# Second layer: two PSUM banks for scores and for transposed probabilities, a ring of ten slots, and work moved from GpSimd to ScalarE and VectorE

## The diff under test

The ring for this stage gets 10 slots (`long_ring`), with 10 for `lo` and 6 for `hi`; a `hi` slot is written again only once TensorE has used the block that it held. To make room, the tensor `biased` goes (scores plus bias are written into `probs`), and `bias` moves to a place used earlier by the keys' input, so its first load waits for the end of the keys' slab. Scores use banks 5 and 1, transposed probabilities banks 6 and 3, so score(u) and turn_probs(u) wait for the reader of u - 2 where they waited for the reader of u - 1. Of GpSimd's work only the roots (`root`) are left: the squares of keys and queries and the upper half of the output go to ScalarE; normalizing rows (a new step, two blocks after the end of the slab), lowering the sinks, normalizing the probabilities and the lower half of the output go to VectorE.

```diff
-    def __init__(self, nc, name, ring, blocks, depth, early=0):
+    def __init__(self, nc, name, ring, blocks, depth, early=0, hi_depth=None):
         self.nc, self.name, self.raw, self.blocks, self.depth, self.early = nc, name, ring, blocks, depth, early
+        self.hi_depth = hi_depth or depth
...
-        self.hi = sb(f"{self.name}_hi", [P, self.depth, size], F32R)
+        self.hi = sb(f"{self.name}_hi", [P, self.hi_depth, size], F32R)
...
-        return (x[:, n % self.depth, 0:self.size(n)] for x in (self.raw, self.hi, self.lo))
+        return (x[:, n % depth, 0:self.size(n)] for x, depth in ((self.raw, self.depth), (self.hi, self.hi_depth), (self.lo, self.depth)))
...
         act.wait_ge(self.loaded[n % self.depth], 16 * (n // self.depth + 1))
+        if self.hi_depth < self.depth and n >= self.hi_depth:
+            act.wait_ge(self.used, n - self.hi_depth + 1)
         self.nc.scalar.activation(hi, raw, ACT.Copy).then_inc(self.hi_made, 1)
...
-        self.ws = WeightStream(nc, "second_w", keep["ring"], blocks, 7, early=2)
+        self.ws = WeightStream(nc, "second_w", keep["long_ring"], blocks, 10, early=2, hi_depth=6)
...
-            biased, probs, o_t = ([sb(f"{n}{b}", [P, PAIRS, P]) for b in range(2)] for n in ("biased", "probs", "o_t"))
+            probs, o_t = ([sb(f"{n}{b}", [P, PAIRS, P]) for b in range(2)] for n in ("probs", "o_t"))
...
-            TURN, SCORE, PROBS, OUT = 4, 5, 6, 7
+            TURN, OUT = 4, 7
+            SCORE, PROBS = (5, 1), (6, 3)
...
             at(start_of(Q_SLAB) + 1, "kv_sum", 0)
+            at(start_of(Q_SLAB) + 2, "rows_norm", 0)
...
                 at(queries_end[g], "q_sum", g)
+                at(queries_end[g] + 2, "rows_norm", g + 1)
...
                                 sp.wait_ge(s_biased, u - 1)
+                            else:
+                                sp.wait_ge(ws.used, end_of(KV_SLAB))
...
-                def norm_queries(g):
-                    pool.wait_ge(rows_taken, g + 2)
-                    q, squared = rows[:, g % 2, :], flat(row_squares[:, :, :])
-                    nc.gpsimd.tensor_tensor(squared, q, q, ALU.mult).then_inc(rows_squared, 1)
-                    root(g + 1)
-                    pool.wait_ge(rows_ready, g + 2)
-                    heads = q.rearrange("p (h c) -> p h c", h=GROUP)
-                    nc.gpsimd.tensor_tensor(heads, heads, along(r_rows[:, :], SWD), ALU.mult).then_inc(rows_normed, 1)
...
-                def lower_sinks(u):
-                    pool.wait_ge(maxed, u + 1)
-                    sinks = neg_sink[:, u // 2 * PAIRS:(u // 2 + 1) * PAIRS]
-                    nc.gpsimd.tensor_tensor(sink_prob[u % 2][:, :], neg_max[u % 2][:, :], sinks, ALU.subtract).then_inc(lowered, 1)
-
-                def split_output(g):
-                    pool.wait_ge(t_free, turn_use[GATE_TURN, g] + 1)
-                    if g == 0:
-                        pool.wait_ge(ws.used, end_of(SUB - 1))
-                    heads = slice(g * PAIRS, (g + 1) * PAIRS)
-                    nc.gpsimd.tensor_copy(o_hi[:, heads, 0:OWN], o_gated[:, :, :]).then_inc(o_hi_made, 1)
-                    pool.wait_ge(o_hi_made, g + 1)
-                    nc.gpsimd.tensor_tensor(o_lo[:, heads, 0:OWN], o_gated[:, :, :], o_hi[:, heads, 0:OWN].bitcast(F32),
-                                            ALU.subtract).then_inc(o_split, 1)
-
-                def norm_probs(u):
-                    pool.wait_ge(inverted, u + 1)
-                    p = probs[u % 2][:, :, :]
-                    nc.gpsimd.tensor_tensor(p, p, along(inverse[u % 2][:, :], P), ALU.mult).then_inc(p_normed, 1)
...
-                    if u >= 1:
-                        pe.wait_ge(s_biased, u)
+                    if u >= 2:
+                        pe.wait_ge(s_biased, u - 1)
                     for m in range(PAIRS):
-                        to = banks[:, SCORE, m * P:(m + 1) * P]
+                        to = banks[:, SCORE[j], m * P:(m + 1) * P]
...
                 def turn_probs(u):
                     pe.wait_ge(p_normed, u + 1)
-                    if u >= 1:
-                        pe.wait_ge(p_split, u)
+                    if u >= 2:
+                        pe.wait_ge(p_split, u - 1)
                     for m in range(PAIRS):
-                        last = nc.tensor.transpose(banks[:, PROBS, m * P:(m + 1) * P], probs[u % 2][:, m, :], ident[:, :])
+                        last = nc.tensor.transpose(banks[:, PROBS[u % 2], m * P:(m + 1) * P], probs[u % 2][:, m, :], ident[:, :])
                     last.then_inc(p_full, 1)
...
+                        act.wait_ge(rows_summed, i + 1)
+                        nc.scalar.activation(flat(row_squares[:, :, :]), rows[:, i % 2, :], ACT.Square).then_inc(rows_squared, 1)
...
+                def round_output(g):
+                    act.wait_ge(t_free, turn_use[GATE_TURN, g] + 1)
+                    if g == 0:
+                        act.wait_ge(ws.used, end_of(SUB - 1))
+                    nc.scalar.activation(o_hi[:, g * PAIRS:(g + 1) * PAIRS, 0:OWN], o_gated[:, :, :], ACT.Copy).then_inc(o_hi_made, 1)
...
-                    else:
-                        dve.wait_ge(rows_normed, m + 1)
                     dve.wait_ge(rows_squared, m + 1)
                     nc.vector.tensor_reduce(r_rows[:, :], flat(row_squares[:, :, :]).rearrange("p (h c) -> p h c", c=SWD), AX.X,
                                             ALU.add).then_inc(rows_summed, 1)
+
+                def norm_rows(m):
+                    dve.wait_ge(rows_ready, m + 1)
+                    if m == 0:
+                        for n in range(2):
+                            nc.vector.tensor_tensor(k_twice[:, :, :, n, :],
+                                                    rows[:, :, 0:SWKV * SWD].rearrange("p j (g c) -> p j g c", g=SWKV),
+                                                    along(r_rows[:, :].rearrange("p (j g) -> p j g", j=2), SWD), ALU.mult)\
+                                .then_inc(rows_normed, 1)
+                    else:
+                        heads = rows[:, (m - 1) % 2, :].rearrange("p (h c) -> p h c", h=GROUP)
+                        nc.vector.tensor_tensor(heads, heads, along(r_rows[:, :], SWD), ALU.mult).then_inc(rows_normed, 1)
...
-                        dve.wait_ge(exped, u - 1)
-                    nc.vector.tensor_tensor(flat(biased[b][:, :, :]), banks[:, SCORE, :], flat(bias[:, b, :, :]), ALU.add)\
+                        dve.wait_ge(p_full, u - 1)
+                    nc.vector.tensor_tensor(flat(probs[b][:, :, :]), banks[:, SCORE[b], :], flat(bias[:, b, :, :]), ALU.add)\
                         .then_inc(s_biased, 1)
                     dve.wait_ge(s_biased, u + 1)
-                    nc.vector.tensor_reduce(neg_max[b][:, :], biased[b][:, :, :], AX.X, ALU.max, negate=True).then_inc(reduced, 1)
+                    nc.vector.tensor_reduce(neg_max[b][:, :], probs[b][:, :, :], AX.X, ALU.max, negate=True).then_inc(reduced, 1)
                     dve.wait_ge(reduced, u + 1)
                     if u == 0:
                         dve.wait_ge(sink_made, 2)
-                    nc.vector.tensor_tensor(neg_max[b][:, :], neg_max[b][:, :], neg_sink[:, g * PAIRS:(g + 1) * PAIRS], ALU.min)\
-                        .then_inc(maxed, 1)
+                    sinks = neg_sink[:, g * PAIRS:(g + 1) * PAIRS]
+                    nc.vector.tensor_tensor(neg_max[b][:, :], neg_max[b][:, :], sinks, ALU.min).then_inc(maxed, 1)
+                    dve.wait_ge(maxed, u + 1)
+                    nc.vector.tensor_tensor(sink_prob[b][:, :], neg_max[b][:, :], sinks, ALU.subtract).then_inc(lowered, 1)
 
                 def invert(u):
                     b = u % 2
                     dve.wait_ge(exped, u + 1)
-                    if u >= 2:
-                        dve.wait_ge(p_normed, u - 1)
                     nc.vector.tensor_tensor(inverse[b][:, :], row_sum[b][:, :], sink_prob[b][:, :], ALU.add).then_inc(divided, 1)
                     dve.wait_ge(divided, u + 1)
                     nc.vector.reciprocal(inverse[b][:, :], inverse[b][:, :]).then_inc(inverted, 1)
+                    dve.wait_ge(inverted, u + 1)
+                    p = probs[b][:, :, :]
+                    nc.vector.tensor_tensor(p, p, along(inverse[b][:, :], P), ALU.mult).then_inc(p_normed, 1)
 
                 def rest_probs(u):
                     dve.wait_ge(p_hi, u + 1)
-                    nc.vector.tensor_tensor(flat(pt_lo[u % 2][:, :, :]), banks[:, PROBS, :], flat(pt_hi[u % 2][:, :, :]).bitcast(F32),
+                    nc.vector.tensor_tensor(flat(pt_lo[u % 2][:, :, :]), banks[:, PROBS[u % 2], :], flat(pt_hi[u % 2][:, :, :]).bitcast(F32),
                                             ALU.subtract).then_inc(p_split, 1)
+
+                def rest_output(g):
+                    heads = slice(g * PAIRS, (g + 1) * PAIRS)
+                    dve.wait_ge(o_hi_made, g + 1)
```

(7 more changed lines are left out.)

## What the kernel has to compute

```python
def shared_kv(x, kv_norm_g, w_kv, k_norm_g):        # 4 kv heads of 64
    kv = (rmsnorm(x, kv_norm_g) @ w_kv).reshape(B, S, 2, 4, 64)
    return rmsnorm(kv[:, :, 0], k_norm_g), kv[:, :, 1]

def swa_layer(x, norm_g, w_in, q_norm_g, sinks, w_o, k_sh, v_sh, slopes):
    q, gate = jnp.split(rmsnorm(x, norm_g) @ w_in, [SW_WIDTH], axis=-1)   # 2048 each
    q = rmsnorm(q.reshape(B, S, 32, 64), q_norm_g)
    # window of 128 keys, distance bias, one learned sink per head in the softmax
    o = sliding_window_sink_attention(q, k_sh, v_sh, sinks, slopes)
    o = o.reshape(B, S, SW_WIDTH) * jax.nn.silu(gate)
    return x + o @ w_o
```

## The kernel as it stood

| What | Value |
|---|---|
| Median of 3 runs | 973.59 us (972.68 to 981.04) |
| Profiled execution | 977.17 us, span 974.0 us on the slowest core (core 1) |
| Spans of the 8 cores | 960.6 to 974.0 us |
| TensorE matmul busy | 882.0 us (91%) |
| VectorE busy | 606.2 us (62%) |
| ScalarE busy | 533.3 us (55%) |
| GpSimd busy | 292.6 us (30%) |
| Weight blocks of this stage | 136 loads of 512 KB |

### One profiled run, no edit

How to read it: one execution, slowest core, us unless ns; L and a number is a source line. 1 busy time by engine, 2 the same in 40 slices (tenths; PEclk the granted TensorE clock), 3 DMA queues, 4 the chain that set the end, 5 groups by cost and what they waited for, 6 DMA issues and landing times. The chain is left out here.

```text
span 974.0 us, 14362 instructions; the slowest of 8 cores (960.6 to 974.0 us)
## 1 busy us (share of the span) xinstructions
PE 882.0 (91%) x5610; PEld 808.3 (83%) x5610; DVE 606.2 (62%) x871; ACT 533.3 (55%) x1097; POOL 292.6 (30%) x384
## 2 busy tenths in 40 slices
PE   4999959988898999999999999976999987887887
PEld 3999949978788899999899999866999865776665
DVE  4444269657684355556565555554778488989866
ACT  5565465545354555555555555534455476766744
POOL 0001040184955433333234333200112143624300
PEclk9899968999899999999999999977888999999989
DMA  8784256655460100001000000006776598778886
GB/s 255 209 278 151 76 189 182 189 162 150 141 195 2 45 22 23 23 24 43 22 23 23 23 23 22 23 22 214 225 232 202 155 319 264 227 254 264 261 254 218
DMA packets 41618, 137.06 MB, mean 141 GB/s; under 512 B 7888, under 2 KB 8336, under 8 KB 39760
## 3 DMA queue, kind: packets, MB, share of 16 engines
q1 hardware_dynamic: 41552, 136.16, 44.9%
HBM read 135.09 MB, written 1.05 MB: 140 GB/s over the span
## 5 line engine op out<-in xcount | busy, mean ns | idle before, releaser
L129 DVE TENSOR_TENSOR sl_second_w_lo<-ring,sl_second_w_hi 128x1024 fp32r<-128x1024 f32 x136 | 177.4, 1317 | 66.8 <-ACT sl_second_w_hi L122 65.4
L122 ACT ACTIVATE sl_second_w_hi<-ring 128x1024 fp32r<-128x1024 f32 x136 | 142.2, 1057 | 89.6 <-DMA ring<-in_second_blocks 87.8
L141 PE MATMUL la_kv<-kv_w_hi,c_hi 128*128 128x256 f32 x512 | 149.5, 292 | 0.0
L143 PE MATMUL la_kv<-kv_w_hi,c_lo 128*128 128x256 f32 x512 | 144.9, 283 | 0.0
L142 PE MATMUL la_kv<-kv_w_lo,c_hi 128*128 128x256 f32 x512 | 144.8, 283 | 0.0
L151 PE MATMUL q_banks<-q_x_both,q_query_w_hi 128*128 128x384 f32 x320 | 105.9, 399 | 15.0 <-DVE q_query_w_lo L129 8.6
L142 PEld LDWEIGHTS la_kv<-kv_w_lo,c_hi 128*128 128x128 f32 x512 | 97.9, 191 | 0.0
L143 PEld LDWEIGHTS la_kv<-kv_w_hi,c_lo 128*128 128x128 f32 x512 | 97.9, 191 | 0.0
L141 PEld LDWEIGHTS la_kv<-kv_w_hi,c_hi 128*128 128x128 f32 x512 | 97.7, 191 | 0.1
L141 PE MATMUL kl_banks<-kl_latent_w_hi,kl_x_hi 128*128 128x288 f32 x256 | 79.0, 308 | 14.7 <-DVE kl_latent_w_lo L439 13.1
L151 PE MATMUL sl_banks<-qn,sl_second_w_hi 128*128 128x384 f32 x256 | 83.7, 398 | 9.3 <-DVE sl_second_w_lo L129 9.3
(11 more groups left out here) (254 smaller groups left out, 2271.5 us busy)
## 6 DMA issues: line engine op xcount, KB each, us to landing
ring<-in_second_blocks SPq DMA_DIRECT2D x136, 512.0 KB, 5.1
ring<-in_gate_blocks SPq DMA_DIRECT2D x40, 512.0 KB, 4.6
ring<-in_x_rows SPq DMA_DIRECT2D x8, 1024.0 KB, 6.0
kv_w_raw<-in_ukv_blocks SPq DMA_DIRECT2D x16, 512.0 KB, 3.7
x_place<-in_x_tiles SPq DMA_DIRECT2D x6, 1024.0 KB, 6.7
ring<-in_uq_blocks SPq DMA_DIRECT2D x16, 384.0 KB, 3.2
kl_raw<-in_latent_blocks SPq DMA_DIRECT2D x8, 576.0 KB, 11.6
x_place<-in_x_tiles SPq DMA_DIRECT2D x8, 256.0 KB, 12.0
```

What stands on the lines that cost most here:

```text
L122: self.nc.scalar.activation(hi, raw, ACT.Copy).then_inc(self.hi_made, 1)
L129: self.nc.vector.tensor_tensor(lo, raw, hi.bitcast(F32), ALU.subtract).then_inc(self.lo_made, 1)
L141: nc.tensor.matmul(to, a_hi, b_hi, start=clear, stop=False, skip_group_check=True)
L143: return nc.tensor.matmul(to, a_lo, b_hi, start=False, stop=last, skip_group_check=True)
```

## Timing with the edit

New time over old: 0.994, so faster.

The changed kernel takes 966.99 us (median of 20 runs) beside 973.24 us of the kernel before in the same comparison. The ratio is 0.994, with an interval of 0.9917 to 0.9963: faster by about 6.2 us, where about 13.5 were forecast. The time lies in the stated range, but the gain is less than half of the forecast.

The account below looks back on a forecast made before the run. No engine was taken as full: TensorE's 34 idle us in 194 could be won, with VectorE at 89% the next limit in the first stretch. About 9 us there plus 4 to 5 from the output slabs: 973.6 - 13.5 = 960 us, range 951 to 969.

Parts of the forecast that it names:

- The first stretch: The 140 us with attention beside the weights, from about 780 us on; about 9 us to be won there.
- 15 us of waits: First stretch, TensorE: score(u) waits 8.4 us for its one bank's reader, turn_probs(u) 6.5; part returns as waits for weights.
- 15 us of idle time: First stretch: VectorE, busy 124.9 of 140 us, keeps its total about the same, leaving at most 15 us to win.
- VectorE's balance: VectorE gains about 13 us of moved work and may lose up to 12 us on 92 splits; total about the same.
- The output slabs: The last 54 us: 4 to 5 us won, 1.5 to 2 from the output split, the rest from loads ahead.
- the loads ahead: Ten slots: three more loads in flight or in store cover more of ScalarE's 45.7 us wait, also in the last stretch.
- The other side: VectorE's splits stay long, its 13 us more eat the idle time, probability chains end later: 976 us; slower by over 1% 0.04.

## Afterwards

### Why the prediction missed the size of the gain

The direction held, and the size did not: 6.2 us were won, not about 13.5. The main cause is that VectorE paces the slabs of queries and gates: the second banks took away 12 us of TensorE's waits for it, and other waits for it took their place.

**The first stretch was mis-sized: 9 us forecast, 3 to 4 measured.** The step that failed was to take TensorE's 15 us of waits for the readers of the one score bank and the one bank of transposed probabilities as time to be won, less a part, on the ground that VectorE still had 15 us of idle time. Those readers are VectorE's own instructions, and VectorE paces this stage by its program order and its turns with ScalarE. With two banks TensorE ran ahead until it met VectorE's next outputs: the waits of 12 us (mean of the cores) vanished, and those for the output copy, the weight rests and the normalized rows grew from 1.3, 0.6 and under 1 us to 5.4, 5.0 and 3.6. The stage of queries and gates (TensorE's slabs of them, mean of the cores in one profiled execution each) went from 135.3 to 131.0 us, and by 2.8 us if the two slowest cores of before are left out (133.8 to 131.0).

This is shown, not only read from the waits. With one bank for each put back, the kernel took 965.31 us beside 966.99, and the stage 131.1 us. With the weight loads halved, so that half of each block never arrives, the stage took 130.9 us. With half of VectorE's weight rests left out, and all loads and all of TensorE's products kept, the stage fell to 112.8 us and the kernel to 940.75 us. So the main cause of the small gain is VectorE: 114.3 us of work in a stage of 131.0, and a further 11.6 us in which it stood waiting for ScalarE's upper parts, since both serve each other in order. The 15 us of idle time that the forecast counted as room were mostly such turns (16.2 us of waits for upper parts in this stage before). The longer ring did not remove them: ScalarE's wait for loads in this stage, 25.0 us before, disappeared, and with seven slots put back it waits 10.1 us again, but the stage takes only 0.8 us more (131.8). That these turns by themselves cost the stage time is read from the waits; no run took them away alone.

**VectorE's balance was right.** Forecast were 13 us of moved work, paid for by up to 12 us of shorter splits of weight blocks. Its busy time in the stage went from 115.6 to 114.3 us, and a split from 1.343 to 1.220 us (mean of the cores). That GpSimd was what stretched them is shown: with all the moved work back on GpSimd a split took 1.350 us again. The Trainium skill, page "SBUF — State Buffer", section "Who interferes with whom", states that a VectorE instruction with two inputs in SBUF contends with a GpSimd instruction that reads SBUF. The trace agrees: the splits have two such inputs, and they got shorter when GpSimd fell silent, while VectorE's reductions over 128x512, with one input, stayed at 0.686 us.

**The output slabs came out right in size, and partly by luck.** 4 to 5 us were forecast, 1.5 to 2 of them from a shorter split of the output and the rest from weight loads ahead, and 4.3 were measured (62.7 to 58.4). But TensorE's wait for the last output split only went from 3.0 to 2.5 us, and its waits for weight rests from 5.1 to 4.6. About 2.6 us of the 4.3 are TensorE's own busy time, 52.6 to 50.0 us at granted clocks of 0.94 and 0.99, which the forecast did not count, and the rest is shorter waits. What the loads ahead are worth is not shown: with seven slots put back the stage takes 60.8 us and the kernel 968.47, but with ten slots and only the second banks taken away the stage takes 60.4 us, in a kernel of 965.31. The loads do cost something there: halved, they bring the stage to 53.9 us.

**The measured gain needs the move off GpSimd, at the end of the attention above all.** With all the moved work back on GpSimd, but two banks and ten slots kept, the kernel took 972.64 us, a ratio of 1.000 (0.9979 to 1.0022) to the kernel before. With the output split alone back there it took 971.42 us, and the output slabs 64.6 us instead of 58.4. The split stands between the attention and the last products of the first output slab. On GpSimd its cast, the first half of the split, took longer with the ring of ten and the two banks than before them: 3.81 us on all 8 cores, against 0.61 on six cores of the kernel before and 1.54 on the other two. In its time VectorE ran three weight rests back to back, where it ran none or one before; that the longer ring had made them ready is likely, but no run with seven slots shows it. TensorE then waited 6.0 us instead of 2.5, and its products after the wait took longer, 52.7 us in all instead of 50.0, at a mean granted clock of 0.92 instead of 0.99: together the 6.2 us that the stage grew. So ring and banks without the move win nothing in the whole time. The move without ring and banks was not run, so how much it wins alone stays open; and so does the share of the output split, as its ratio of 0.9963 (0.9932 to 0.9994) overlaps with the 0.994 of the whole change.

**The other side did not come.** It was 976 us, if VectorE's splits of weight blocks stayed long and its added work ate its idle time; they did not stay long (1.343 to 1.220 us).

### What to carry to other kernels

Before a wait is counted as gain, look at which engine ends it: when the waits that go and the waits that stay are all for the same in-order engine, a second buffer may only move them, as here; less work on that engine is what shortened the stage (131.0 to 112.8 us with half of the weight rests left out). Idle time that such an engine spends waiting for its partner is not room to be counted on. A short step on GpSimd that stands on the path between two stages is worth trying on other engines when VectorE is dense at that moment: here it kept the output slabs at 58.4 us instead of 64.6.

### What the runs showed of the hardware that was not expected

GpSimd's cast of 128x512 lasted 0.61 to 1.61 us in the kernel before. It lasted 3.81 us where three VectorE splits of weight blocks (3.48 us together) ran back to back from just before its start, on all 8 cores of two kernels: the changed one with all the moved work back on GpSimd, and with the output split alone back there. It ended 0.47 us after the third split; on core 1 of the kernel before, where one split ran, it took 1.54 us and also ended 0.47 us after it. So it looks held through all three, with no turn between them. The forecast had only counted what GpSimd costs VectorE, not the reverse.

A longer pause cost TensorE twice. The granted clock and busy time after the pause of 6.0 us (output split alone on GpSimd, core 1). The columns are the stretch and its length in us, busy us and instructions of TensorE's products, its weight loads, VectorE, ScalarE and GpSimd, then the granted clock, the share of the DMA engines and GB/s:

```profile
890.00:903.00 13.00, 11.42 (x56) 8.74 (x56) 13.00 (x15) 8.23 (x10) 3.68 (x2) 1.00 0.74 241
903.00:909.00 6.00, 0.05 (x1) 0.08 (x1) 3.99 (x4) 1.06 (x1) 5.07 (x2) 0.75 0.19 68
909.00:921.00 12.00, 12.00 (x45) 9.76 (x46) 4.09 (x4) 3.95 (x4) 0.00 (x0) 0.84 0.46 135
```

and after the pause of 2.5 us (changed kernel, core 1):

```profile
900.00:912.50 12.50, 8.76 (x44) 6.52 (x42) 12.50 (x16) 10.09 (x14) 0.00 (x0) 1.00 0.73 225
912.50:925.00 12.50, 12.42 (x55) 10.32 (x56) 7.53 (x7) 5.87 (x6) 0.00 (x0) 1.00 0.52 173
```

After the longer pause the clock was part of the time at 1.2 GHz instead of 2.4, and TensorE did 45 products in 12.0 us, where it did 55 in 12.5 us at a full granted clock. The first product after it took 0.76 us, against 0.47; in the kernel before, on the same core, it took 0.77 us after a pause of 3.25. A shorter pause is no safeguard: on core 0 of the kernel before, after one of 2.43 us, the first two products took 0.47 and 0.39 us, but from 1.2 us after the pause one took 0.63. The Trainium skill, page "TensorE: Matmul & The Clock Gate", section "What's actually happening", states that the clock is gated down when TensorE has been idle and released by activity; the trace agrees for the pause of 6.0 us: the granted clock was 1.00 before it, 0.75 in it and 0.84 after it.
